# Memory attention with both heads of a half in each visit: five visits in place of ten

## The chip, the cores and the metric

One core of a Trainium2 chip runs the whole program in one launch. The metric is device time in microseconds (us): the kernel before takes 2531.14 us, the median of 3 runs (2531.11 to 2531.54). The engines are named as in the profile: PE is TensorE (PEld its weight loads), DVE is VectorE, ACT is ScalarE, SP is SyncE, whose queue issues the weight transfers. GpSimd (POOL) does next to nothing.

## What is computed

Two transformer blocks in float32 on 256 tokens (S) of width 2048 (D). The second block has three branches: a gated convolution, a latent attention, and the memory attention that this change is about. Cut to that branch:

```python
q = rms_norm(q_raw.reshape(b, s, MEM_HEADS, MEM_HEAD_DIM), qn_g)      # 4 heads of 256
k, v = jnp.split(rms_norm(mem, mem_norm_g) @ w_mem_kv, 2, axis=-1)    # 256 memory tokens
k = rms_norm(k.reshape(b, m, MEM_HEADS, MEM_HEAD_DIM), kn_g)
v = v.reshape(b, m, MEM_HEADS, MEM_HEAD_DIM)
sc = jnp.einsum("bqhd,bmhd->bhqm", q, k, preferred_element_type=jnp.float32) * (MEM_HEAD_DIM ** -0.5)
p = jax.nn.softmax(sc, axis=-1)
mem_y = jnp.einsum("bhqm,bmhd->bqhd", p.astype(v.dtype), v).reshape(b, s, MEM_WIDTH)
o_mem = (mem_y * jax.nn.silu(mem_z)) @ w_mem_out
```

q_raw and mem_z are slices of `h @ w_in`; so are the gates g_conv, g_mla and g_mem, 2048 columns each.

## The kernel before

**Granules.** Nearly all the work is 256 tokens times a weight matrix. A weight matrix is read in chunks of 512 columns, and a chunk in granules of 128x1024 numbers (two tiles of 128 rows). SP brings a granule into one of 8 buffers (`raw`). ACT copies it rounded into `w_hi` (line 1112), DVE subtracts to get the rest, `w_lo` (line 1520); both have 4 buffers (SPL = 4). PE then issues 12 matmuls of 512 columns for it (function `granule`, lines 483 to 485), and its last one counts up `w_used`, for which ACT waits before it writes the same buffer again: ACT's copy of granule n waits for PE's end of granule n - 4, DVE's subtraction for ACT's copy, and PE's granule n for DVE's subtraction (`lo_done`).

**Units.** Work that is no granule (transposes, attention) is a unit: one bank of 128x512 in `bankt`, four in turn, made by `unit`, which waits for `unit_src` (its operand is ready) and `unit_free` (the bank is free) and then counts up `unit_done`. A unit or several side by side, between two granules, are called a visit here.

**Background.** While ACT and DVE work on a unit's result, PE is given granules of chunks that wait for nothing: `background` lists them and `back(k)` lets PE do k of them. Each engine's program is written out in the same order by hand. On ACT and DVE the class `Walk` has the counterpart `W.back(k)`: it splits granules (copy or subtraction) so far ahead that four are ready or under way before the k that PE takes. `lead` is the number split and not yet taken, and each call splits `min(SPL - lead, most)` more before k are taken off it. When PE's k granules complete a chunk, that chunk goes into `finished`, and the next call of `W.back`, or `W.back_end`, first or after its splits runs `take` on it: for a gate chunk ACT then writes the tanh of the product (line 1158) and so frees the accumulator. `W.back_end` runs `take` for what is left and then splits on until four granules of the next chunk are split.

**Memory attention.** It is done in two halves (`h2`) of two heads (`hh`) each, from about 1494 to 1547 us and from about 1591 to 1644 us of the span. A half begins with the chunks `ez` (mem_z) and `eq` (the queries). Then two `ge` chunks, 16 granules, are the background. ACT squares the queries, DVE computes their norms and writes both heads' scaled queries into `stage` (line 2300). For each head there are five steps, each a unit of its own with granules before it: turn the queries (`turn_pair`, which transposes, line 566; ACT writes them to `eqT`, line 1385), scores (line 843; DVE takes the maximum, line 2320, ACT the exponential into `mem_scores`, line 1392), turn the probabilities (line 566; DVE copies them to `mem_probs`, line 2334), product with the values (line 860; DVE scales and gates them into `stage`, line 2343), turn the result (line 566; ACT rounds it into `XH["B"]` in `split_unit`, line 1124, DVE subtracts into `XL["B"]` in `low_part`, line 1614). So a half has ten visits, and the granules before them are 3, 2, 2, 1, 1 and 1, 2, 2, 1, 1. What follows the first half is the second half's `ez` chunk; what follows the second is the `mem_out` chunk.

The first four granules of the next chunk are called granules 17 to 20 in what follows, and the 16 of the background 1 to 16.

Of the kernel before, what the change touches and what calls it, by code (L numbers as in the profile page):

```python
# [29 lines left out]
ALU = mybir.AluOpType  # L30
# [225 lines left out]
def build(nc, ap, out, scratch):  # L256
# [3 lines left out]
    with ExitStack() as ctx:  # L260
# [32 lines left out]
        def area(kb, nkb):  # L293
            return arena[:, int(kb * 256):int((kb + nkb) * 256)]
# [30 lines left out]
        fin_g = area(8, 8)  # L325
        memx = area(28, 16).rearrange("p (t n) -> p t n", t=T)
        memkT = work[:].rearrange("p (h k s) -> p h k s", h=EH, k=2)
        mem_scores, mem_probs = area(38, 2), area(40, 2)
        memv = area(44, 8).rearrange("p (t n) -> p t n", t=T)
        cgt = area(0, 4).rearrange("p (t n) -> p t n", t=T)  # L330
        bgt = area(4, 4).rearrange("p (t n) -> p t n", t=T)
        vT = arena[:, 8 * 256:8 * 256 + 4 * (S + 2)].rearrange("p (k s) -> p k s", k=4)
        cvT = work[:, 0:1024], area(40, 4)
        merged2 = area(16, 16).rearrange("p (k t n) -> p k t n", k=4, t=T)
        silz = area(32, 16).rearrange("p (k t n) -> p k t n", k=4, t=T)
        side2 = area(48, 4).rearrange("p (t n) -> p t n", t=T)
# [16 lines left out]
        squared = area(16, 8).rearrange("p (k t n) -> p k t n", k=2, t=T)  # L353
        ezs = area(32, 4).rearrange("p (t n) -> p t n", t=T)
        eq_squares = area(0, 4).rearrange("p (t n) -> p t n", t=T)
        eqT = area(36, 2).rearrange("p (k s) -> p k s", k=2)

        grow_first, grow = arena[0:GAINS[0][1], 0:P], arena[0:NG - GAINS[0][1], P:2 * P]
        x_squared = area(24, 16).rearrange("p (k t n) -> p k t n", k=4, t=T)
# [106 lines left out]
        def _(pe):  # L466
# [98 lines left out]
            def tr(o, i):  # L565
                return pe.transpose(o, i, ident[0:i.shape[0], 0:i.shape[0]])  # L566
# [81 lines left out]
            for g in range(AKV):  # L648
                for b in range(T):
# [13 lines left out]
                    for u in range(nblk // 4):  # L663
                        def fill(bk, s, u=u):
                            for k in range(4):
                                last = tr(bk[:, k * P:(k + 1) * P], work[:, (4 * u + k) * P:(4 * u + k + 1) * P])
                            return last
# [159 lines left out]
            for h2 in range(2):  # L827
                if h2 == 0:
                    first_mem_gate(next_one("ez"))
                else:  # L830
                    one("ez")
                one("eq")
                background("ge", "ge")
                back(3)
                for hh in range(2):
                    h = 2 * h2 + hh
                    unit(turn_pair)
                    back(2)

                    def fill(bk, s, h=h):  # L840
                        for t in range(T):
                            for k in range(2):
                                last = mm(bk[:, t * 256:(t + 1) * 256], eqT[:, k, t * P:(t + 1) * P], memkT[:, (h + 2) % EH, k, :],
                                          start=(k == 0), stop=(k == 1))
                        return last
                    pe.wait_ge(unit_free, U.at())
                    unit(fill)
                    back(2)

                    def fill(bk, s):  # L850
                        for k in range(4):
                            last = tr(bk[:, k * P:(k + 1) * P], mem_scores[:, k * P:(k + 1) * P])
                        return last
                    unit(fill)
                    back(1)

                    def fill(bk, s, h=h):
                        for t in range(T):
                            for k in range(2):
                                last = mm(bk[:, t * 256:(t + 1) * 256], mem_probs[:, (2 * t + k) * P:(2 * t + k + 1) * P],  # L860
                                          memv[:, k, h * ED:(h + 1) * ED], start=(k == 0), stop=(k == 1))
                        return last
                    unit(fill)
                    back(1)
                    unit(turn_pair)
                    back(1 - hh)
            XS.n += 1
            n, chunks = next((n, cc) for nm, n, cc in SEG if nm == "mem_out")
            for _ in range(n):
# [224 lines left out]
        def _(act):  # L1094
# [277 lines left out]
            for h2 in range(2):  # L1372
                gated()
                W.split_next(SPL - 1)
                act.wait_ge(w_used, W.E.at(this().grans))
                act.activation(eq_squares, acc[W.C.slot(2)][:], ACT.Square).then_inc(squares_done, 1)
                done_chunk()
                W.background(2)
                W.back(3)
                for hh in range(2):  # L1380
                    W.back(2)
                    act.wait_ge(unit_done, W.U.at(1))
                    for k in range(2):
                        g = GCOL["mem_qn_g_2"] + k
                        ins = act.activation(eqT[:, k, :], W.bank()[:, k * S:(k + 1) * S], ACT.Copy, scale=gcol[:, g:g + 1])
                    ins.then_inc(unit_free, 1)
                    skip_units(1)
                    W.back(2)
                    act.wait_ge(act_req, W.R.at(1))
                    for t in range(T):  # L1390
                        o = slice(t * 256, (t + 1) * 256)
                        ins = act.activation(mem_scores[:, o], W.bank()[:, o], ACT.Exp, scale=float(ED) ** -0.5,
                                             bias=sm[:, 16 + t:17 + t], accum_out=sm[:, 24 + t:25 + t])
                    ins.then_inc(act_done, 1)
                    W.R.next()
                    W.back(1)
                    W.back(1)
                    W.back(1 - hh)
                    skip_units(3)
                    split_unit("B", 8 + 4 * h2 + 2 * hh)  # L1400
                W.back_end()
            plain(4)
# [102 lines left out]
        def _(dve):  # L1505
# [774 lines left out]
            for h2 in range(2):  # L2280
# [16 lines left out]
                TT(four[1], four[1], r_two.unsqueeze(2).to_broadcast([P, T, 2]), ALU.mult).then_inc(step, 1)  # L2297
                dve.wait_ge(step, V.next())
                for hh in range(2):
                    ins = TT(stage[:, W.U.slot(4, 5 * hh), :].rearrange("p (t n) -> p t n", t=T), a[:, :, hh * ED:(hh + 1) * ED],  # L2300
                             four[1][:, :, hh:hh + 1].to_broadcast([P, T, ED]), ALU.mult)
                    if hh == 0:
                        ins.then_inc(unit_src, 1)
                        dve.wait_ge(unit_src, SRC.next())
                    else:
                        ins.then_inc(acc_free[W.C.slot(2, -1)], 1)
                        dve.wait_ge(acc_free[W.C.slot(2, -1)], W.C.rounds(2, 1))
                W.background(2)
                W.back(3)
                for hh in range(2):  # L2310
                    if hh:
                        dve.sem_inc(unit_src, 1)
                        SRC.n += 1
                    W.back(2)
                    dve.sem_inc(unit_src, 1)
                    SRC.n += 1
                    W.U.next()
                    W.back(2)
                    dve.wait_ge(unit_done, W.U.at(1))
                    dve.tensor_reduce(sm[:, 16:18], W.bank().rearrange("p (t k) -> p t k", t=T), AX.X, ALU.max, negate=True).then_inc(step, 1)  # L2320
                    dve.wait_ge(step, V.next())
                    TS(sm[:, 16:18], sm[:, 16:18], float(ED) ** -0.5, None, ALU.mult).then_inc(act_req, 1)
                    dve.wait_ge(act_req, REQ.next())
                    dve.wait_ge(act_done, W.R.next())
                    dve.sem_inc(unit_free, 1)
                    W.U.next()
                    dve.sem_inc(unit_src, 1)
                    SRC.n += 1
                    dve.reciprocal(sm[:, 24:26], sm[:, 24:26]).then_inc(step, 1)
                    dve.wait_ge(step, V.next())  # L2330
                    TT(sm[:, 24:26], sm[:, 24:26], r_two, ALU.mult).then_inc(step, 1)
                    dve.wait_ge(step, V.next())
                    dve.wait_ge(unit_done, W.U.at(1))
                    CP(mem_probs, W.bank()).then_inc(unit_free, 1)
                    dve.wait_ge(unit_free, W.U.next())
                    dve.sem_inc(unit_src, 1)
                    SRC.n += 1
                    W.back(1)
                    dve.wait_ge(unit_done, W.U.at(1))
                    b = W.bank()  # L2340
                    ns = stage[:, W.U.slot(4, 1), :].rearrange("p (t n) -> p t n", t=T)
                    for t in range(T):
                        ins = STT(ns[:, t, :], b[:, t * 256:(t + 1) * 256], sm[:, 24 + t:25 + t], ezs[:, t, hh * ED:(hh + 1) * ED],
                                  ALU.mult, ALU.mult)
                    ins.then_inc(unit_free, 1)
                    dve.wait_ge(unit_free, W.U.next())
                    dve.sem_inc(unit_src, 1)
                    SRC.n += 1
                    W.back(1)
                    W.back(1 - hh)  # L2350
                    low_part("B", 8 + 4 * h2 + 2 * hh)
                W.back_end()
            activations()
# [273 lines left out]
```

## Time and profile before

The profiled execution took 2530.99 us, with a span of 2529.2 us between its first and last instruction.

| | PE | DVE | ACT | POOL |
|---|---|---|---|---|
| busy us | 2517.1 | 1545.0 | 1134.5 | 0.2 |
| share of the span | 100% | 61% | 45% | 0% |

The granted TensorE clock is 0.999 of full speed on average, and the 16 DMA engines are busy a little over half of the time. PE's busy time counts a matmul until its modelled end, and matmuls overlap: one is listed with 0.39 us and the next starts 0.23 us after it. So a listed busy time of 100% says that PE is never long without work, not how much time it loses; losses are read from the distance between the starts of matmuls. Rows of the timeline give start, duration, engine, line, operation and tiles; several instructions of one line are merged (x4).

### The profile page before, as it was taken

What the parts mean: (1) busy time and instruction counts of PE and PEld (TensorE: products, weight loads), DVE (VectorE), ACT (ScalarE), POOL (GpSimd) and SP (SyncE); (2) the same over time, 40 slices, a digit from 0 to 9 for tenths busy, and PEclk for the clock granted to TensorE, in tenths of its full rate; (3) what the DMA queues carried; (4) which work ended last, traced back from release to release, by engine and by line L of the source; (5) the groups of instructions that cost most, each with busy time, mean ns of one, the idle gap of its engine ahead of it and who ended that gap; (6) DMA issues with size and microseconds to landing.
All of it is one profiled execution on the core that took longest, in us unless ns stands there. A gap on an engine that the chain in (4) does not pass through costs nothing. (4 is left out here: it accounts for less than half of the span.)

```text
span 2529.2 us, 30214 instructions
## 1 busy us (share of the span) xinstructions
PE 2517.1 (100%) x11622; PEld 2078.1 (82%) x11622; DVE 1545.0 (61%) x2115; ACT 1134.5 (45%) x1441; POOL 0.2 (0%) x4
## 2 busy tenths in 40 slices
PE   9999999999999999999999999999999999999999
PEld 7777778888888888888888888888888888888887
DVE  6666664466556555557556765567557757664554
ACT  5444434444444444443545454434435555544443
POOL 0000000000000000000000000000000000000000
PEclk9999999999999999999999999999999999999999
DMA  9655456566666666655556555565665455556554
GB/s 272 209 167 159 134 165 193 191 213 190 190 183 186 187 191 192 188 187 188 194 195 205 184 183 175 166 185 186 190 188 175 155 171 176 157 182 182 186 190 135
DMA packets 234795, 464.34 MB, mean 184 GB/s; under 512 B 19290, under 2 KB 26112, under 8 KB 234272
## 3 DMA queue, kind: packets, MB, share of 16 engines
q1 hardware_dynamic: 233440, 458.37, 58.2%
q10 hardware_dynamic: 1216, 4.07, 0.5%
q8 instruction: 92, 1.51, 0.2%
q14 instruction: 47, 0.39, 0.0%
HBM read 459.90 MB, written 2.49 MB: 183 GB/s over the span
## 5 line engine op out<-in xcount | busy, mean ns | idle before, releaser
L1520 DVE TENSOR_TENSOR w_lo<-raw,w_hi 128x1024 fp32r<-128x1024 f32 x864 | 1040.8, 1219 | 799.7 <-ACT w_hi L1112 783.2
L1112 ACT ACTIVATE w_hi<-raw 128x1024 fp32r<-128x1024 f32 x864 | 905.1, 1056 | 1132.9 <-PE acc L485 1025.8
L483 PE MATMUL acc<-w_hi,x_hi_A 128*128 128x512 f32 x1880 | 744.6, 396 | 1.6 <-DVE w_lo L1520 1.6
L485 PE MATMUL acc<-w_hi,x_lo_A 128*128 128x512 f32 x1880 | 733.5, 390 | 0.0
L484 PE MATMUL acc<-w_lo,x_hi_A 128*128 128x512 f32 x1880 | 732.7, 390 | 0.0
L483 PE MATMUL acc<-w_hi,x_hi_B 128*128 128x512 f32 (+1 forms) x1216 | 473.2, 389 | 0.0
L485 PE MATMUL acc<-w_hi,x_lo_B 128*128 128x512 f32 (+1 forms) x1216 | 470.2, 387 | 0.0
L484 PE MATMUL acc<-w_lo,x_hi_B 128*128 128x512 f32 (+1 forms) x1216 | 469.8, 386 | 0.0
L483 PEld LDWEIGHTS acc<-w_hi,x_hi_A 128*128 128x128 f32 x1880 | 353.3, 188 | 84.5 <-issue 11.3
L485 PEld LDWEIGHTS acc<-w_hi,x_lo_A 128*128 128x128 f32 x1880 | 353.2, 188 | 74.8
L484 PEld LDWEIGHTS acc<-w_lo,x_hi_A 128*128 128x128 f32 x1880 | 353.6, 188 | 71.0 <-issue 0.5
L483 PEld LDWEIGHTS acc<-w_hi,x_hi_B 128*128 128x128 f32 x1216 | 228.4, 188 | 45.2 <-issue 1.4
L485 PEld LDWEIGHTS acc<-w_hi,x_lo_B 128*128 128x128 f32 x1216 | 228.2, 188 | 45.1
L484 PEld LDWEIGHTS acc<-w_lo,x_hi_B 128*128 128x128 f32 x1216 | 228.4, 188 | 44.0
L784 PE MATMUL acc<-w_hi,x_hi_B 128*128 128x512 f32 x176 | 68.7, 390 | 0.0
L786 PE MATMUL acc<-w_hi,x_lo_B 128*128 128x512 f32 x176 | 68.5, 389 | 0.0
L785 PE MATMUL acc<-w_lo,x_hi_B 128*128 128x512 f32 x176 | 68.5, 389 | 0.0
L784 PE MATMUL banks<-w_hi,x_hi_B 128*128 128x512 f32 x176 | 68.5, 389 | 0.0
L785 PE MATMUL banks<-w_lo,x_hi_B 128*128 128x512 f32 x176 | 68.5, 389 | 0.0
L786 PE MATMUL banks<-w_hi,x_lo_B 128*128 128x512 f32 x176 | 68.5, 389 | 0.0
L2183 DVE TENSOR_TENSOR x_lo_B<-arena,x_hi_B 128x256 fp32r<-128x256 f32 x88 | 31.5, 420 | 12.9 <-ACT x_hi_B L1342 12.8
L786 PEld LDWEIGHTS acc<-w_hi,x_lo_B 128*128 128x128 f32 x176 | 33.0, 188 | 6.9
(268 smaller groups left out, 1277.9 us busy)
## 6 DMA issues: line engine op xcount, KB each, us to landing
raw<-in_w_in_dram SPq DMA_DIRECT2D x376, 512.0 KB, 3.9
raw<-in_w_ffn_gate_dram SPq DMA_DIRECT2D x88, 512.0 KB, 3.9
raw<-in_w_ffn_up_dram SPq DMA_DIRECT2D x88, 512.0 KB, 4.3
raw<-in_w_ffn_down_dram SPq DMA_DIRECT2D x88, 512.0 KB, 4.4
raw<-in_w_out_dram SPq DMA_DIRECT2D x32, 512.0 KB, 4.5
raw<-in_w_mem_kv_dram SPq DMA_DIRECT2D x32, 512.0 KB, 4.4
raw<-in_w_mla_out_dram SPq DMA_DIRECT2D x32, 512.0 KB, 4.4
raw<-in_w_o_dram SPq DMA_DIRECT2D x32, 512.0 KB, 4.6
```

Source lines behind the costliest of these rows:

```text
L483: mm(o, xh, hi[:, k, :], start=(kt == first_k), stop=False)
L484: mm(o, xh, lo[:, k, :], start=False, stop=False)
L485: last = mm(o, xl, hi[:, k, :], start=False, stop=(kt == (last_k or c.kts) - 1))
L784: mm(o[q][t], xh, hi, start=first, stop=False)
L785: mm(o[q][t], xh, lo, start=False, stop=False)
L786: ins = mm(o[q][t], xl, hi, start=False, stop=last)
L1112: ins = act.activation(w_hi[:, s, 0:n], raw[:, r, 0:n], ACT.Copy)
L1520: ins = dve.tensor_tensor(w_lo[:, s, 0:n], raw[:, r, 0:n], w_hi32[:, s, 0:n], ALU.subtract)
L2183: ins = TT(XL["B"][:, b + k, :], ffT[:, o + k, :], XH["B"][:, b + k, :].bitcast(F32), ALU.subtract)
```

## The change

Both heads of a half are done in the same visit at each of the five steps, so a half has five visits of two units each, with 4, 3, 3, 3 and 3 granules in front of them (`MEM_BACK`). For this `mem_scores`, `mem_probs` and `eqT` get a second buffer each, in parts of `arena` that are free then, and the small statistics of the two heads get columns of their own. The reciprocal and its product with the norm are done once for both heads. The units' order on all engines changes with it, also the slots of `stage`. The matrix work is the same.

```diff
+        MEM_BACK = 4, 3, 3, 3, 3
@@ PE
-                back(3)
-                for hh in range(2):
-                    h = 2 * h2 + hh
+                back(MEM_BACK[0])
+                heads = (2 * h2, 2 * h2 + 1)
+                for _ in heads:
                     unit(turn_pair)
-                    back(2)
+                back(MEM_BACK[1])
+                pe.wait_ge(unit_free, U.at())
+                for hh, h in enumerate(heads):
...
-                    pe.wait_ge(unit_free, U.at())
                     unit(fill)
-                    back(2)
...
+                back(MEM_BACK[2])
+                for hh in range(2):
+                    unit(lambda bk, s, hh=hh: turn_four(bk, mem_scores[hh]))
+                back(MEM_BACK[3])
+                for hh, h in enumerate(heads):
...
                     unit(fill)
-                    back(1)
+                back(MEM_BACK[4])
+                for _ in heads:
                     unit(turn_pair)
-                    back(1 - hh)
@@ ACT
-                W.back(3)
+                W.back(MEM_BACK[0])
+                W.back(MEM_BACK[1])
                 for hh in range(2):
-                    W.back(2)
                     act.wait_ge(unit_done, W.U.at(1))
...
-                    W.back(2)
+                W.back(MEM_BACK[2])
+                for hh in range(2):
                     act.wait_ge(act_req, W.R.at(1))
...
-                    W.back(1)
-                    W.back(1)
-                    W.back(1 - hh)
-                    skip_units(3)
+                    skip_units(1)
+                W.back(MEM_BACK[3])
+                W.back(MEM_BACK[4])
+                skip_units(4)
+                for hh in range(2):
                     split_unit("B", 8 + 4 * h2 + 2 * hh)
                 W.back_end()
@@ DVE
+                W.back(MEM_BACK[0])
+                W.back(MEM_BACK[1])
+                dve.sem_inc(unit_src, 2)
...
+                W.back(MEM_BACK[2])
                 for hh in range(2):
...                                             (maximum and scale, head by head)
+                for hh in range(2):
                     dve.wait_ge(act_done, W.R.next())
...
+                for hh in range(2):
                     dve.wait_ge(unit_done, W.U.at(1))
-                    CP(mem_probs, W.bank()).then_inc(unit_free, 1)
+                    CP(mem_probs[hh], W.bank()).then_inc(unit_free, 1)
...
-                    W.back(1)
+                W.back(MEM_BACK[3])
+                for hh in range(2):
                     dve.wait_ge(unit_done, W.U.at(1))
...                                             (scale and gate, L2343)
-                    W.back(1)
-                    W.back(1 - hh)
+                W.back(MEM_BACK[4])
+                for hh in range(2):
                     low_part("B", 8 + 4 * h2 + 2 * hh)
                 W.back_end()
```

## Rows read from the trace of the kernel before

**Rows 1.** The page's section on busy time: engine, us, share, instructions.
```profile
PE 2517.1 (100%) x11622; PEld 2078.1 (82%) x11622; DVE 1545.0 (61%) x2115; ACT 1134.5 (45%) x1441; POOL 0.2 (0%) x4
```
**Rows 2.** Who PE waited for: us in total, times, longest us.
```profile
PE acc L483 <- DVE w_lo L1520: 1.6, 4, 0.6
```
**Rows 3.** Timeline of PE, one granule apart: start us, us, engine, line, instruction.
```profile
1649.78 0.39 PE L483 MATMUL acc<-w_hi,x_hi_B 128*128 128x512 f32 x1
...
1652.50 0.39 PE L483 MATMUL acc<-w_hi,x_hi_B 128*128 128x512 f32 x1
```
**Rows 4.** Timeline of PE: the first two visits of the first half, and its last.
```profile
1501.94 0.60 PE L566 MATMUL banks<-cst,stage 128*128 128x128 f32 x4
1502.30 0.48 PE L483 MATMUL acc<-w_hi,x_hi_A 128*128 128x512 f32 x1
...
1507.87 1.89 PE L843 MATMUL banks<-work,arena 128*128 128x256 f32 x8
1509.41 0.58 PE L483 MATMUL acc<-w_hi,x_hi_A 128*128 128x512 f32 x1
...
1547.18 0.48 PE L483 MATMUL acc<-w_hi,x_hi_A 128*128 128x512 f32 x1
```
**Rows 5.** Timeline of PE: a visit of two transposing units elsewhere in the kernel.
```profile
1803.66 1.03 PE L566 MATMUL banks<-cst,arena 128*128 128x128 f32 x8
1804.45 0.48 PE L483 MATMUL acc<-w_hi,x_hi_A 128*128 128x512 f32 x1
```
**Rows 6.** Timeline of DVE: the queries written to stage, and the split of granule 4.
```profile
1498.87 1.42 DVE L2300 TENSOR_TENSOR stage<-acc,sm 128x512 f32<-128x512 f32 x2
1500.32 1.23 DVE L1520 TENSOR_TENSOR w_lo<-raw,w_hi 128x1024 fp32r<-128x1024 f32 x1
```
**Rows 7.** Timeline of PE and DVE: turning the probabilities, the product with the values.
```profile
1515.05 0.60 PE L566 MATMUL banks<-cst,arena 128*128 128x128 f32 x4
...
1515.76 0.69 DVE L2334 COPY arena<-banks 128x512 f32<-128x512 f32 x1 [2.88 <-PE banks L566]
...
1516.60 2.36 DVE L1520 TENSOR_TENSOR w_lo<-raw,w_hi 128x1024 fp32r<-128x1024 f32 x2
...
1518.24 1.89 PE L860 MATMUL banks<-arena 128*128 128x256 f32 x8
...
1520.17 0.88 DVE L2343 SCALAR_TENSOR_TENSOR stage<-banks,sm,arena 128x256 f32<-128x256 f32 x2 [1.21 <-PE banks L860]
...
1521.19 1.22 DVE L1520 TENSOR_TENSOR w_lo<-raw,w_hi 128x1024 fp32r<-128x1024 f32 x1
```
**Rows 8.** Timeline of ACT, then of DVE, around the last visit of the first half.
```profile
1547.08 1.06 ACT L1112 ACTIVATE w_hi<-raw 128x1024 fp32r<-128x1024 f32 x1 [3.40 <-PE acc L485]
1548.05 1.25 ACT L1158 ACTIVATE arena<-acc,sm 128x512 f32<-128x512 f32 x2
1549.19 0.60 ACT L1124 ACTIVATE x_hi_B<-banks 128x512 fp32r<-128x512 f32 x1
...
1549.90 0.69 DVE L1614 TENSOR_TENSOR x_lo_B<-banks,x_hi_B 128x512 fp32r<-128x512 f32 x1 [0.49 <-ACT x_hi_B L1124]
```
**Rows 9.** Timeline of DVE and PE: PE waits for a split.
```profile
1747.51 2.36 DVE L1520 TENSOR_TENSOR w_lo<-raw,w_hi 128x1024 fp32r<-128x1024 f32 x2
...
1748.80 0.50 PE L483 MATMUL acc<-w_hi,x_hi_A 128*128 128x512 f32 x1 [0.17 <-DVE w_lo L1520]
```
**Rows 10.** Timeline of PE, then a stretch's busy times (PE, PEld, DVE, ACT, POOL), PEclk, DMA share, GB/s.
```profile
279.17 1.95 PE L700 MATMUL banks<-cst,arena 128*128 128x2 f32 x16 [0.25 <-DVEq L1978]
280.98 0.48 PE L483 MATMUL acc<-w_hi,x_hi_A 128*128 128x512 f32 x1
...
282.79 0.63 PE L483 MATMUL acc<-w_hi,x_hi_A 128*128 128x512 f32 x1
283.22 0.63 PE L484 MATMUL acc<-w_lo,x_hi_A 128*128 128x512 f32 x1
...
280.00:285.00 5.00, 5.00 (x22) 4.16 (x23) 3.76 (x4) 0.26 (x2) 0.00 (x0) 0.70 0.55 172
```

More of the change, by code:

```diff
@@ L327, in build @@
         memkT = work[:].rearrange("p (h k s) -> p h k s", h=EH, k=2)
-        mem_scores, mem_probs = area(38, 2), area(40, 2)
+        mem_scores, mem_probs = (area(38, 2), area(2, 2)), (area(40, 2), area(42, 2))
         memv = area(44, 8).rearrange("p (t n) -> p t n", t=T)
@@ L355, in build @@
         eq_squares = area(0, 4).rearrange("p (t n) -> p t n", t=T)
-        eqT = area(36, 2).rearrange("p (k s) -> p k s", k=2)
+        eqT = tuple(area(kb_, 2).rearrange("p (k s) -> p k s", k=2) for kb_ in (36, 0))
         grow_first, grow = arena[0:GAINS[0][1], 0:P], arena[0:NG - GAINS[0][1], P:2 * P]
@@ L833, in _, with fill @@
                 background("ge", "ge")
-                back(3)
-                for hh in range(2):
-                    h = 2 * h2 + hh
+                back(MEM_BACK[0])
+                heads = (2 * h2, 2 * h2 + 1)
+                for _ in heads:
                     unit(turn_pair)
-                    back(2)
-                    def fill(bk, s, h=h):
+                back(MEM_BACK[1])
+                pe.wait_ge(unit_free, U.at())
+                for hh, h in enumerate(heads):
+                    def fill(bk, s, h=h, hh=hh):
                         for t in range(T):
                             for k in range(2):
-                                last = mm(bk[:, t * 256:(t + 1) * 256], eqT[:, k, t * P:(t + 1) * P], memkT[:, (h + 2) % EH, k, :],
+                                last = mm(bk[:, t * 256:(t + 1) * 256], eqT[hh][:, k, t * P:(t + 1) * P], memkT[:, (h + 2) % EH, k, :],
                                           start=(k == 0), stop=(k == 1))
                         return last
-                    pe.wait_ge(unit_free, U.at())
                     unit(fill)
-                    back(2)
[L850 to L854, printed above, removed]
-                    back(1)
-                    def fill(bk, s, h=h):
+                back(MEM_BACK[2])
[3 more added lines that the diff above has]
+                for hh, h in enumerate(heads):
+                    def fill(bk, s, h=h, hh=hh):
                         for t in range(T):
                             for k in range(2):
-                                last = mm(bk[:, t * 256:(t + 1) * 256], mem_probs[:, (2 * t + k) * P:(2 * t + k + 1) * P],
+                                last = mm(bk[:, t * 256:(t + 1) * 256], mem_probs[hh][:, (2 * t + k) * P:(2 * t + k + 1) * P],
                                           memv[:, k, h * ED:(h + 1) * ED], start=(k == 0), stop=(k == 1))
@@ L863, in _ @@
                     unit(fill)
-                    back(1)
+                back(MEM_BACK[4])
+                for _ in heads:
                     unit(turn_pair)
-                    back(1 - hh)
             XS.n += 1
@@ L1384, in _ @@
                         g = GCOL["mem_qn_g_2"] + k
-                        ins = act.activation(eqT[:, k, :], W.bank()[:, k * S:(k + 1) * S], ACT.Copy, scale=gcol[:, g:g + 1])
+                        ins = act.activation(eqT[hh][:, k, :], W.bank()[:, k * S:(k + 1) * S], ACT.Copy, scale=gcol[:, g:g + 1])
                     ins.then_inc(unit_free, 1)
                     skip_units(1)
-                    W.back(2)
+                W.back(MEM_BACK[2])
+                for hh in range(2):
                     act.wait_ge(act_req, W.R.at(1))
                     for t in range(T):
-                        o = slice(t * 256, (t + 1) * 256)
-                        ins = act.activation(mem_scores[:, o], W.bank()[:, o], ACT.Exp, scale=float(ED) ** -0.5,
-                                             bias=sm[:, 16 + t:17 + t], accum_out=sm[:, 24 + t:25 + t])
+                        o, k = slice(t * 256, (t + 1) * 256), 2 * hh + t
+                        ins = act.activation(mem_scores[hh][:, o], W.bank()[:, o], ACT.Exp, scale=float(ED) ** -0.5,
+                                             bias=sm[:, 16 + k:17 + k], accum_out=sm[:, 24 + k:25 + k])
                     ins.then_inc(act_done, 1)
                     W.R.next()
-                    W.back(1)
-                    W.back(1)
-                    W.back(1 - hh)
-                    skip_units(3)
+                    skip_units(1)
[3 more added lines that the diff above has]
+                for hh in range(2):
                     split_unit("B", 8 + 4 * h2 + 2 * hh)
@@ L2299, in _ @@
                 for hh in range(2):
-                    ins = TT(stage[:, W.U.slot(4, 5 * hh), :].rearrange("p (t n) -> p t n", t=T), a[:, :, hh * ED:(hh + 1) * ED],
+                    ins = TT(stage[:, W.U.slot(4, hh), :].rearrange("p (t n) -> p t n", t=T), a[:, :, hh * ED:(hh + 1) * ED],
                              four[1][:, :, hh:hh + 1].to_broadcast([P, T, ED]), ALU.mult)
@@ L2307, in _ @@
                         dve.wait_ge(acc_free[W.C.slot(2, -1)], W.C.rounds(2, 1))
+                dve.sem_inc(unit_src, 1)
+                SRC.n += 1
                 W.background(2)
-                W.back(3)
-                for hh in range(2):
[L2311 to L2320, printed above, removed]
+                W.back(MEM_BACK[0])
+                W.back(MEM_BACK[1])
+                dve.sem_inc(unit_src, 2)
+                SRC.n += 2
+                W.U.next(2)
+                W.back(MEM_BACK[2])
+                for hh in range(2):
+                    dve.wait_ge(unit_done, W.U.at(1 + hh))
+                    most = sm[:, 16 + 2 * hh:18 + 2 * hh]
+                    dve.tensor_reduce(most, W.bank(hh).rearrange("p (t k) -> p t k", t=T), AX.X, ALU.max, negate=True).then_inc(step, 1)
                     dve.wait_ge(step, V.next())
-                    TS(sm[:, 16:18], sm[:, 16:18], float(ED) ** -0.5, None, ALU.mult).then_inc(act_req, 1)
+                    TS(most, most, float(ED) ** -0.5, None, ALU.mult).then_inc(act_req, 1)
                     dve.wait_ge(act_req, REQ.next())
+                for hh in range(2):
                     dve.wait_ge(act_done, W.R.next())
@@ L2328, in _ @@
                     SRC.n += 1
[L2329 to L2332, printed above, removed]
+                dve.reciprocal(sm[:, 24:28], sm[:, 24:28]).then_inc(step, 1)
+                dve.wait_ge(step, V.next())
+                both = sm[:, 24:28].rearrange("p (h t) -> p h t", h=2)
+                TT(both, both, r_two.unsqueeze(1).to_broadcast([P, 2, T]), ALU.mult).then_inc(step, 1)
+                dve.wait_ge(step, V.next())
+                for hh in range(2):
                     dve.wait_ge(unit_done, W.U.at(1))
-                    CP(mem_probs, W.bank()).then_inc(unit_free, 1)
+                    CP(mem_probs[hh], W.bank()).then_inc(unit_free, 1)
                     dve.wait_ge(unit_free, W.U.next())
@@ L2337, in _ @@
                     SRC.n += 1
-                    W.back(1)
+                W.back(MEM_BACK[3])
+                for hh in range(2):
                     dve.wait_ge(unit_done, W.U.at(1))
-                    b = W.bank()
-                    ns = stage[:, W.U.slot(4, 1), :].rearrange("p (t n) -> p t n", t=T)
+                    ns = stage[:, W.U.slot(4, 2), :].rearrange("p (t n) -> p t n", t=T)
                     for t in range(T):
-                        ins = STT(ns[:, t, :], b[:, t * 256:(t + 1) * 256], sm[:, 24 + t:25 + t], ezs[:, t, hh * ED:(hh + 1) * ED],
+                        k = 24 + 2 * hh + t
+                        ins = STT(ns[:, t, :], W.bank()[:, t * 256:(t + 1) * 256], sm[:, k:k + 1], ezs[:, t, hh * ED:(hh + 1) * ED],
                                   ALU.mult, ALU.mult)
```

## The prediction

> **What bounds the kernel now.** I read the busy table first: PE works all through the span, DVE for 61% and ACT for 45% of it [rows 1]. The list of PE's waits comes next: after the start it waited for a split four times, 1.6 us in all [rows 2]. So the time is PE's, and what PE does or loses goes straight into the end; DVE and ACT matter only where PE comes to a granule whose split isn't done. A listed matmul of 0.39 us says little about PE's pace, so I read starts: twelve matmuls, one granule, take 1652.50 - 1649.78 = 2.72 us, 0.227 each [rows 3].
>
> Then I looked at the stage. In the first half PE goes from the start of the first visit, 1501.94, to the first matmul behind the last, 1547.18, in 45.24 us [rows 4]. Thirteen granules of that are 35.36 us. The ten visits with their joints are the other 9.88 us, with about 0.09 more, because the interval behind a visit's return is longer than 0.227: 9.97 us. None of it is a long wait: the half runs at PE's pace. The second half has the same pattern 97 us later.
>
> **What the merging saves on PE.** The units are the same, twenty of them. Only the joints between units and granules become fewer. A single transposing unit starts the next granule after 1502.30 - 1501.94 = 0.36 us, a score or value unit after 1509.41 - 1507.87 = 1.54 us [rows 4]. Six and four of these are 8.32 us, so ten visits pay 1.65 us for joints, 0.16 each. A visit of two transposing units elsewhere takes 1804.45 - 1803.66 = 0.79 us [rows 5], 0.07 more than twice 0.36. So a new visit of transposes costs 0.79 us and a joint of 0.12 (the cheaper kind), three of them 2.73. The kernel has no two score units side by side; I take 3.10 us (twice 1.54 and a little) and a joint of 0.21 (the dearer kind), two of them 6.62. Sum 9.35, **saved 0.6 us a half**, 1.2 us in all. The bounds: 0, if the joint inside a visit costs as much as the one saved, and 5 x 0.16 = 0.8 a half.
>
> By the Trainium skill (TensorE: Matmul & The Clock Gate, "Architectural detail") PE pulls weight loads ahead of matmuls in flight. By that a joint would cost nothing and the merging would save nothing, 1.2 us less than my sum; the joints in the rows say otherwise, so I keep them.
>
> **What it does to the splits.** This is the part that decides. I walk through `lead`. Three granules are split when the background begins. Before, the calls 3, 2, 2, 1, 1, 1, 2, 2, 1, 1, 0 leave it at 1, 2, 2, 3, 3, 3, 2, 2, 3, 3, 4: at the last visit all of granules 17 to 20 are split. After, the calls 4, 3, 3, 3, 3 leave 0, 1, 1, 1, 1: at visits 2 to 5 **one** granule is ready behind the visit, the next must come out of DVE after it has served both heads. DVE and ACT work off their programs in order, so behind DVE's wait for a unit stands every later subtraction, and PE waits for these. Let V be the start of a visit on PE. PE needs the second granule behind it at V + visit + 2.72 + joint, which is V + 0.79 + 2.72 + 0.10 = V + 3.61 behind transposes and V + 3.10 + 2.72 + 0.20 = V + 6.02 behind the matmul units.
>
> Visit 1 (now behind granule 4): both queries are in stage at 1500.29 as before. Granule 4 is split at 1500.32 + 1.23 = 1501.55, and PE, which used to turn off at 1501.94, needs it then [rows 4, 6]: 0.4 us to spare. Cost nothing; behind this cover each 0.1 us of lateness would be paid in full.
>
> Visit 2 (scores): between it and visit 3 lie 3.1 + 8.2 us, and maximum, scale and exponential of both heads need about 5. Nothing is late.
>
> Visit 3 (probabilities): the copy starts 0.71 us behind the visit and takes 0.69, a semaphore round and the next start take 1516.60 - 1516.45 = 0.15 [rows 7]. So: 0.71 + 0.69 + 0.15 + 0.69 + 0.15 = V + 2.39 begins the split of granule 12, + 1.23 = V + 3.62. From a split's end to PE's start are 0.06 us (1747.51 + 1.23 to 1748.80) [rows 9]: V + 3.68 against 3.61. I take **0.1 us a half**, bounds 0 and 0.3.
>
> Visit 4 (values): line 2343 starts 1.93 us behind the visit for the first head [rows 7], so 1.93 + 1.55 = V + 3.48 for the second; + 0.88 + 0.14 + 1.23 + 0.06 = V + 5.79 against 6.02. Covered, by 0.2 us; bounds 0 and 0.3.
>
> Visit 5 (results), behind granule 16: granule 17 is ready, 18 is not. `W.back_end` stands behind both heads' `split_unit`, and the second `ge` chunk is finished only now, so ACT has its tanh to do first as well. Before, that tanh and the split of granule 20 lay ahead of the single unit [rows 8]. The chain now: first bank turned, ACT starts at 0.71 (as DVE's copy does), + 0.60 copy + 0.11 + 0.69 subtraction on DVE + 0.15 request for the second head = 2.26; ACT's second copy frees ACT after 0.5 (its instructions overlap by 0.1): 2.76; two tanh 1549.19 - 1548.05 = 1.14: 3.90; copy of granule 18, 1.06: 4.96; DVE 0.03 + 1.23, and 0.06 to PE: V + 6.28 [rows 7 to 9]. PE needs it at V + 3.61. **A stall of 2.7 us**, and 0.1 for the long first interval behind it: 2.8 us in each half. The bounds: 1.6 if ACT started as soon as it could and the joints overlapped, or the tanh lay elsewhere; 3.3 with another semaphore round in each of three steps. Behind it granules 19 and 20 come out of DVE every 1.2 us, faster than PE's 2.72, so it is paid once. SP's transfers are issued on DVE's subtractions; they get 3 us later with 8 buffers of 2.72 us each and their queue is not the bound. In the second half `mem_out` asks for the last split before granule 20, which is behind it on DVE anyway.
>
> Sum a half: -0.6 + 0.1 + 2.8 = +2.3 us; two halves +4.6. The profiled execution would go from 2530.99 to 2535.6; it stands 0.15 under the median, so the median of runs becomes 2535.7.
>
> **The clock.** A stall can cost more than itself. At 279.17, after a wait of 0.25 us, PE did 16 matmuls of two columns, 1.81 us until the next dense matmul at 280.98. From 282.4 on matmuls start 0.43 us apart, which is 1.2 GHz, and the granted clock is 0.70 in that stretch of 5 us [rows 10]: 0.30 x 5 x 2 = 3.0 us at half speed, about 1.6 us lost with its tail. Apart from the start no other lull of the trace is as long, and the clock is full in all other stretches. The two new stalls are longer than that lull and emptier, so each may bring the same. One row can't give a rate; I take somewhat under one half for each.
>
> By the Trainium skill (TensorE: Matmul & The Clock Gate, "Why this matters for your kernels") gaps in which PE idles between bursts of matmuls bring the clock down; by that rule taken for both stalls the time would be 2538.9.
>
> **Rivals and chances.**
> - Forecast, 0.37: both stalls and one fall of the clock in the typical run, 2535.7 + 1.6 = **2537.3 us**.
> - Both stalls, no fall, 0.30: 2535.7, with 0.8 us either way from the bounds; one time in four of this case (0.08) it ends above 2536.2.
> - Both stalls and two falls, 0.17: 2535.7 + 3.2 = 2538.9.
> - The other side, not slower, 0.10: the stall at visit 5 doesn't come about, because ACT or DVE has split granule 18 before it serves the heads. It decides at V + 3.61: a split done by then costs nothing. For it speaks only that the splitting has run ahead everywhere so far; against it, that `back(3)` with lead 1 splits up to granule 17. It gives 2531.1 - 1.2 + 0.2 = 2530.1.
> - Further stalls, 0.06: visits 1, 3 and 4 have less to spare than computed, since a wait inside a visit delays each: 0.4 us each, 3 visits, 2 halves, 2.4 on top of 2537.3: 2539.7. For it speak the margins of 0.4, 0.0 and 0.2 us.
>
> About 0.2%, 5.1 us, is what a measurement of this kernel can tell from no change; it ends at 2536.2. Slower: 0.37 + 0.17 + 0.06 + 0.08 = 0.68, less 0.08 for a forecast case whose stalls are at their lower bounds: 0.60. Faster by 0.2% needs more than the joints hold: 0.01. Same: 0.39. For the range I leave out the tenth with no stall and half of the further stalls: 2534.0 to 2539.4.
>
> **What would show it.** In PE's timeline: five visits a half; the joints' saving as 9.35 us of visits instead of 9.97; two waits of L483 for w_lo L1520 of about 2.7 us, one granule behind the fifth visit of each half, with nothing to speak of elsewhere in the halves. On ACT, behind the fifth visit, the order L1124, L1124, L1158 x2, L1112. Behind a stall, matmuls 0.43 us apart and a granted clock under 1 where the clock fell. What would make it wrong: granule 18 split before the fifth visit, or a first matmul behind visits 1, 3 or 4 that waits.

## The result

The changed kernel takes 2537.89 us, the median of 10 runs (2536.24 to 2539.98), against 2531.59 us (2531.11 to 2531.86) for ten runs of the kernel before. The ratio is 1.0026, with a 95% interval of 1.0018 to 1.0034: slower by 6.3 us. Forecast were 2537.3 us and a range of 2534.0 to 2539.4. The spread is part of the result: before's ten runs lie within 0.8 us, these within 3.7.

The profiled execution, 2536.24 us, is the fastest of the ten, and its span is 2534.5 us. Its page, busy times as in [rows 1]:

```profile
span 2534.5 us, 30207 instructions
...
PE 2517.4 (99%) x11622; PEld 2078.0 (82%) x11622; DVE 1544.1 (61%) x2111; ACT 1133.8 (45%) x1441; POOL 0.2 (0%) x4
```

The work is the same; the 5.3 us more of span are not in PE's busy time, which grew by 0.3. Who PE waited for (us in total, times, longest), first over the whole span, as in [rows 2], then for 1480 to 1660 us alone:

```profile
PE acc L484 <- DVE w_lo L1519: 6.6, 6, 2.5
...
PE acc L484 <- DVE w_lo L1519: 5.0, 2, 2.5
```

Two new waits hold 5.0 us, one in each half. Here is the first in PE's timeline, with the fifth visit ahead of it (matmuls between left out):

```profile
1546.15 1.03 PE L567 MATMUL banks<-cst,stage 128*128 128x128 f32 x8
1546.94 0.48 PE L484 MATMUL acc<-w_hi,x_hi_A 128*128 128x512 f32 x1
...
1549.54 0.39 PE L486 MATMUL acc<-w_hi,x_lo_A 128*128 128x512 f32 x1
1552.42 0.50 PE L484 MATMUL acc<-w_hi,x_hi_A 128*128 128x512 f32 x1 [2.50 <-DVE w_lo L1519]
1552.76 0.39 PE L485 MATMUL acc<-w_lo,x_hi_A 128*128 128x512 f32 x1
```

One granule (17) goes through, then 2.88 us lie between two starts that should be 0.23 apart: 2.65 us lost, and 0.11 more on the first interval after it. What PE waited for is seen on ACT and DVE, the same stretch, to be compared with [rows 8]:

```profile
1546.79 0.60 ACT L1121 ACTIVATE x_hi_B<-banks 128x512 fp32r<-128x512 f32 x1 [10.95 <-PE banks L567]
1548.34 0.60 ACT L1121 ACTIVATE x_hi_B<-banks 128x512 fp32r<-128x512 f32 x1 [0.95 <-DVEq L1602]
1548.83 1.26 ACT L1155 ACTIVATE arena<-acc,sm 128x512 f32<-128x512 f32 x2
1549.97 3.90 ACT L1109 ACTIVATE w_hi<-raw 128x1024 fp32r<-128x1024 f32 x4
...
1547.49 0.69 DVE L1613 TENSOR_TENSOR x_lo_B<-banks,x_hi_B 128x512 fp32r<-128x512 f32 x1 [4.80 <-ACT x_hi_B L1121]
1549.04 0.69 DVE L1613 TENSOR_TENSOR x_lo_B<-banks,x_hi_B 128x512 fp32r<-128x512 f32 x1 [0.86 <-ACT x_hi_B L1121]
1551.14 4.63 DVE L1519 TENSOR_TENSOR w_lo<-raw,w_hi 128x1024 fp32r<-128x1024 f32 x4 [1.41 <-ACT w_hi L1109]
```

ACT rounds the first head's result, waits for DVE's request, rounds the second's, does the gate's tanh, and only then copies granule 18 (1549.97). DVE subtracts it from 1551.14, and PE starts at 1552.42, which is 6.27 us behind the visit. ACT had stood idle for 10.95 us before the visit: the splits could have been done then.

### The profile page after: what moved, and what is told of

It is laid out like the page before. It is cut to its first block and busy times, and to the rows that moved or that the text cites. A ratio compares the mean times of both kernels' runs of the same rounds, so it can differ in the third digit from the quotient of the medians.

```text
span 2534.5 us, 30207 instructions
## 1 busy us (share of the span) xinstructions
PE 2517.4 (99%) x11622; PEld 2078.0 (82%) x11622; DVE 1544.1 (61%) x2111; ACT 1133.8 (45%) x1441; POOL 0.2 (0%) x4
## 5 line engine op out<-in xcount | busy, mean ns | idle before, releaser
L486 PEld LDWEIGHTS acc<-w_hi,x_lo_B 128*128 128x128 f32 x1216 | 228.2, 188 | 45.4
L786 PEld LDWEIGHTS banks<-w_lo,x_hi_B 128*128 128x128 f32 x176 | 33.0, 188 | 6.9
```

What stands on the lines that cost most here:

```text
L486: last = mm(o, xl, hi[:, k, :], start=False, stop=(kt == (last_k or c.kts) - 1))
L786: mm(o[q][t], xh, lo, start=False, stop=False)
```

## The experiments

Lines of a kernel here are those of its own file. Each was timed beside the kernel before on the same chip: 2531.64 us there in the first four, 2531.48 in the last three, 27 runs each (within 2530.6 and 2532.9).

**The changed kernel once more.**

> The changed kernel itself, once more, for its spread and one more profile. Theory A (two stalls of 2.75 us behind the fifth visits, net of 0.17 us a half that the merging saves, and in each run 0, 1 or 2 falls of TensorE's clock at 1.6 us each): 2536.8 us plus 0, 1.6 or 3.2, median about 2538; runs in steps, and where the profile's execution is above 2537.5 its PE timeline has matmuls 0.43 us apart behind a stall. Theory B (no clock falls; the runs above 2537 are a general spread): the profile shows the full clock there in an execution above 2537.5 too.

Median 2537.99 us of 11 runs, 2536.48 to 2538.68: four runs at 2536.48 to 2536.62, one at 2537.04, six at 2537.99 to 2538.68. The profiled execution took 2538.06 us (span 2536.3). Its second stall, in PE's timeline, then the stretches around it (busy of PE, PEld, DVE, ACT, POOL, then PEclk, DMA share, GB/s):

```profile
1652.32 0.50 PE L484 MATMUL acc<-w_hi,x_hi_B 128*128 128x512 f32 x1 [2.47 <-DVE w_lo L1519]
...
1653.60 0.43 PE L486 MATMUL acc<-w_hi,x_lo_B 128*128 128x512 f32 x1
1653.83 0.63 PE L484 MATMUL acc<-w_hi,x_hi_B 128*128 128x512 f32 x1
1654.26 0.63 PE L485 MATMUL acc<-w_lo,x_hi_B 128*128 128x512 f32 x1
...
1645.00:1650.00 5.00, 4.84 (x26) 3.74 (x24) 1.38 (x2) 2.37 (x5) 0.00 (x0) 1.00 0.33 116
1650.00:1655.00 5.00, 2.69 (x9) 2.21 (x10) 3.97 (x4) 3.77 (x4) 0.00 (x0) 0.88 0.27 79
1655.00:1660.00 5.00, 5.00 (x18) 3.93 (x18) 1.89 (x2) 1.24 (x2) 0.00 (x0) 0.78 0.86 294
```

From 1653.83 on, eight matmuls start 0.43 us apart instead of 0.23, at 1.2 GHz, and the granted clock is 0.88 and 0.78. That is 8 x 0.20 = 1.6 us, and this execution is 1.8 us longer than the other profiled one, which has the same two stalls, and the full clock behind both. So theory B, which wanted the full clock in this execution, is out. That the other upper runs are falls of the clock too is argued from where they lie; they have no trace.

**The splits done ahead.** In both halves, on ACT and on DVE; `W.ahead(n)` splits the next n granules at once:

```diff
                 W.back(MEM_BACK[4])
                 skip_units(4)
+                W.ahead(2)
                 for hh in range(2):
                     split_unit("B", 8 + 4 * h2 + 2 * hh)
@@ DVE
                 W.back(MEM_BACK[4])
+                W.ahead(2)
                 for hh in range(2):
                     low_part("B", 8 + 4 * h2 + 2 * hh)
+                if h2:
+                    activations()
                 W.back_end()
-            activations()
@@ PE, mem_out
-                        if g == c.grans - 1:
+                        if g == c.grans - 2:
                             pe.wait_ge(x_split, XS.n)
```

> ACT and DVE split granules 18 and 19 before they serve the fifth visit (in the second half the signal that mem_out's last granules wait for is given ahead of the last splits, and waited for one granule earlier). Theory A: both stalls go, and with them the falls of the clock: before's time less 2 x 0.2 us, that is 0.4 us under before, with a spread as small as before's (under 1 us). Theory B: the stalls go, but the spread of 3 to 4 us stays. Theory C (the joints hold 0.6 us a half, as the prediction's sum had it): 1.2 us under before.

Median 2531.43 us, 0.2 under before, 11 runs within 2530.81 and 2532.17. Both stalls are gone, and so is the wide spread: these runs lie within 1.4 us, before's 27 within 2.0. Its waits have before's one row again [rows 2]:

```profile
PE acc L484 <- DVE w_lo L1520: 1.6, 4, 0.6
```

Theory A's 0.4 us and the measured 0.2 can't be told apart at this spread. Against theory C's 1.2 us speak the medians, though the interval of the ratio, 0.9990 to 1.0008, alone would leave room for it; PE's timeline decides. Counted like before's 9.97 us, the five visits take 9.80 and 9.82 us in the two halves, the small wait behind the third visit included, and theory C's sum would have 9.35 and 0.1. The merged visits by themselves bring next to nothing.

**The tanh behind the copy of granule 18.** On ACT only:

```diff
                     split_unit("B", 8 + 4 * h2 + 2 * hh)
+                W.ahead(1)
                 W.back_end()
```

> On ACT the copy of granule 18 is put before the gate's tanh; all else as in the changed kernel. Theory A: the chain behind the fifth visit is shorter by the tanh, 1.14 us, so the stall is 1.6 us a half: 2536.8 - 2.3 = 2534.5 without a fall of the clock, and falls are rarer than at 2.7 us, so the median is 2534.5 to 2536. Rival (DVE's serving of two heads in turn, not ACT's tanh, sets the end of the chain): no change, 2536.8 to 2538.

Median 2534.65 us (2534.14 to 2535.11). The interval at the stall is 1.74 us in place of 2.88, so 1.14 us are gone, to the hundredth the two tanh that were moved. Its ACT timeline:

```profile
1548.75 0.60 ACT L1121 ACTIVATE x_hi_B<-banks 128x512 fp32r<-128x512 f32 x1 [0.95 <-DVEq L1603]
1549.25 1.05 ACT L1109 ACTIVATE w_hi<-raw 128x1024 fp32r<-128x1024 f32 x1
1550.20 1.26 ACT L1155 ACTIVATE arena<-acc,sm 128x512 f32<-128x512 f32 x2
```

ACT's order sets the chain's end; the rival is out. And the runs are close together again, within 1.0 us: none of the 11 lies as far up as a fall of 1.6 us would put it, and in the profiled one the granted clock is 1.00 behind both stalls.

**A longer stall.** On ACT, four copies of constants to places that nobody reads any more:

```diff
                     split_unit("B", 8 + 4 * h2 + 2 * hh)
+                for k in (0, 2, 36, 38):
+                    act.activation(area(k, 2), cst[:, 0:512], ACT.Copy)
                 W.back_end()
```

> ACT copies four times 128x512 constants to spare places between the heads' results and the gate's tanh, in both halves: the stall gets about 4 x 0.5 = 2.0 us longer, 4.7 us a half. Theory A: 2536.8 + 4.0 = 2540.8 without falls; at such a stall the clock falls nearly always, so 2 x 1.6 more, median 2543 to 2544, and the profile shows matmuls 0.43 us apart behind both stalls. Theory B (no falls): 2541 to 2542, clock full in the profile.

Median 2544.75 us (5 runs, 2544.16 to 2545.43), a little over theory A's 2543 to 2544. The stall's interval is 4.96 us, 2.08 more than before the edit. PE behind the first stall:

```profile
1554.01 0.79 PE L484 MATMUL acc<-w_hi,x_hi_A 128*128 128x512 f32 x1 [4.57 <-DVE w_lo L1521]
1554.60 0.63 PE L485 MATMUL acc<-w_lo,x_hi_A 128*128 128x512 f32 x1
1555.03 0.63 PE L486 MATMUL acc<-w_hi,x_lo_A 128*128 128x512 f32 x1
```

The clock has fallen already when PE starts again, and matmuls stay 0.43 us apart until 1559.30, behind the second stall until the window read ends at 1661.8. From the return of the fifth visit, 1546.46, to the next half's first visit, 1608.42, are 240 matmuls, and they take 7.56 us more than their pace; in the changed kernel's first profile, without a fall, the same 240 take 2.94 more (1546.94 to 1604.28). Of the 4.62 between them 2.08 is the longer stall, so this fall costs 2.5 us, not 1.6. The five runs lie within 1.3 us; no steps show at this length.

**One half only.** `W.ahead(2)` on ACT and DVE as above, under `if h2 == 0:`, and nothing else.

> Granules 18 and 19 are split ahead in the first half only; the second half is as in the changed kernel, so there is one stall of 2.65 us. Theory A (the stalls add up, and each brings a fall of the clock in about half of the runs): before + 2.5 = 2534.1 without a fall, 2535.7 with one, runs in these two groups and none above 2536.5. Rival (the loss isn't bound to the two stalls one by one): 2537 or more, or no change.

Median 2535.25 us (11 runs): three at 2533.61 to 2534.07, eight at 2534.91 to 2535.80. Two groups, near the places forecast, though the upper one holds more than half. The profiled execution, 2533.92, is of the lower group and has one wait of 2.5 us and the full clock behind it; the upper group has no trace, and the gap of 0.84 us between the groups is less than the spread of the kernel before. That a stall brings its own 2.5 us is shown, that it brings its own chance of a fall is argued.

**Both heads asked for at once.** On DVE:

```diff
+                for _ in range(2):
+                    ask_high()
                 for hh in range(2):
-                    low_part("B", 8 + 4 * h2 + 2 * hh)
+                    low_part("B", 8 + 4 * h2 + 2 * hh, asked=True)
```

> At the fifth visit DVE asks ACT for both heads' rounded copies at once, in place of asking for the second after it has subtracted the first; all else as in the changed kernel. Theory A (the chain's term of 0.6 + 0.1 + 0.7 + 0.15 for the first head is mostly taken off ACT's path): ACT's second copy starts about 0.5 us behind its first in place of 1.55, the stall shrinks by 1.0 to 1.65 us, 2 us under the changed kernel without a fall: 2534.8, and falls of the clock are rare. Rival (granule 18's subtraction waits for DVE's own second head, which isn't earlier): under 0.5 us gained.

Median 2534.59 us (2533.93 to 2535.23), forecast 2534.8. ACT's timeline:

```profile
1546.77 1.09 ACT L1121 ACTIVATE x_hi_B<-banks 128x512 fp32r<-128x512 f32 x2 [10.95 <-PE banks L567]
1547.74 1.27 ACT L1155 ACTIVATE arena<-acc,sm 128x512 f32<-128x512 f32 x2
1548.88 3.91 ACT L1109 ACTIVATE w_hi<-raw 128x1024 fp32r<-128x1024 f32 x4
```

The tanh starts 0.97 us behind the first copy in place of 2.04 (1548.83 - 1546.79), and the stall's interval is 1.83 us in place of 2.88. So handing one head after the other between the two engines was worth 1.05 us of the stall. The runs lie within 1.3 us, and the granted clock of the profiled one is 1.00 behind both stalls: no fall of the clock shows here either.

**Other numbers in front.** Merged visits, with 7 (as 4 and 3), 3, 2, 2 and 2 granules before them:

```diff
-        MEM_BACK = 4, 3, 3, 3, 3
+        MEM_BACK = 4, 3, 3, 2, 2, 2
@@ PE, and in the same way ACT and DVE; the later indices go up by one
                 back(MEM_BACK[0])
+                back(MEM_BACK[1])
```

> Merged visits with 7, 3, 2, 2, 2 granules in front of them, the first 7 as two calls of 4 and 3: a visit with 2 in front has 2 split granules behind it, not 1. Theory A: at the fifth visit granules 17 and 18 are ready, the chain of 6.3 us ends where PE comes to granule 19 (0.79 + 2 x 2.72 + 0.1 = 6.33 us), so no stall of over 0.1 us and no fall of the clock there; the small stall behind the third visit (0.15 us) goes too: 0.6 us under before, and the profile has no wait for w_lo in the halves. Rival (the granules put in front of the first visit are missed elsewhere, so a new wait opens behind visit 1 or 2): more than 1 us over before.

Median 2530.98 us (2530.27 to 2531.80), 0.5 us under before, ratio 0.9999 with an interval of 0.9990 to 1.0008: no difference that this comparison can prove, but both stalls are gone, and the one behind the third visit too. PE's waits for splits are before's 1.6 us. The last copy of a granule on ACT ahead of the visit is at 1537.48; granule 19 comes in time by a hair, with an interval of 0.29 us where 0.23 is the pace.

## Why the prediction was right, point by point

**The stall behind the fifth visit: right.** The chain was summed to V + 6.28 us from six rows of before; it ended at V + 6.27. Single terms were off by up to 0.08 and cancelled: the first copy began at 0.64, not 0.71, and DVE's subtraction began 0.11 us behind the end of ACT's copy (1549.97 + 1.06, to 1551.14), not 0.03. The stall came out as 2.65 us with 0.11 behind it, for 2.7 and 0.1. Three of the runs take single terms out of that sum: the tanh (1.14 us), the hand-over between heads (1.05 us) and the missing split itself (all).

**The counts of `lead`: right.** This step decided the sign. Visits that wait on DVE with k granules in front have 4 - k split ones behind them; with 2 in front the stalls are gone, in a kernel that is otherwise the changed one.

**The saving on PE: mis-sized.** The forecast was 0.6 us a half, visits of 9.35 in place of 9.97 us, with visit 3's 0.1 us of waiting counted apart. The five visits take 9.79 in the first half, and 0.15 of that is visit 3's wait; in the run with other numbers in front, where this wait is gone, they take 9.63. So merging saved 0.3 us a half. The failed term is the 3.10 us for two score or value units and the joint of 0.21 saved there. PE's timeline after; the last two rows are read in narrower windows:

```profile
1513.65 3.61 PE L845 MATMUL banks<-work,arena 128*128 128x256 f32 x16
1516.91 0.58 PE L484 MATMUL acc<-w_hi,x_hi_A 128*128 128x512 f32 x1
1517.33 0.40 PE L485 MATMUL acc<-w_lo,x_hi_A 128*128 128x512 f32 x1
...
1514.94 0.81 PE L845 MATMUL banks<-work,arena 128*128 128x256 f32 x3
...
1516.45 0.81 PE L845 MATMUL banks<-work,arena 128*128 128x256 f32 x3
```

Sixteen matmuls take 3.26 us to the next start, and the long interval behind them, 0.42, is the same as behind eight. So a single unit is 1.54 + 0.19 = 1.73 us and a pair 3.26 + 0.19 = 3.45, twice as much. The seventh to ninth matmul, across the border of the two units, take the same 0.81 us as the last three, one start every 0.216. The last of them starts at 1516.88, only 0.03 ahead of the granule's first. What I read as a joint is this last matmul's time, shown one row late, and is not saved by merging. Transposes save a little: 2 x (0.36 + 0.12) against 0.79 + 0.10, some 0.07 us a pair. The rest of the 0.3 is no joint at all. In the kernel before, the sixth visit stands only one granule behind the fifth and came late, 0.31 us behind the last matmul and then 0.41 us long, 0.13 us more than the others:

```profile
1525.69 0.39 PE L485 MATMUL acc<-w_hi,x_lo_A 128*128 128x512 f32 x1
1526.00 0.66 PE L566 MATMUL banks<-cst,stage 128*128 128x128 f32 x4
1526.41 0.48 PE L483 MATMUL acc<-w_hi,x_hi_A 128*128 128x512 f32 x1
```

For the score and value units, what the Trainium skill says of weight loads (TensorE: Matmul & The Clock Gate, "Architectural detail"), by which merging saves nothing, came nearer than my sum; the transposes did save a little. That weight loads pulled ahead are the reason, no run here shows.

**Visit 3: right in size.** 0.1 us was forecast. The intervals at the start of granule 12 are 0.26 and 0.34, together 0.15 us over the pace:

```profile
1528.95 0.50 PE L484 MATMUL acc<-w_hi,x_hi_A 128*128 128x512 f32 x1
1529.29 0.40 PE L485 MATMUL acc<-w_lo,x_hi_A 128*128 128x512 f32 x1
```

Visits 1, 2 and 4 cost nothing, as computed; the rival of further stalls didn't occur.

**The sum.** The stalls are 2.76 and 2.74, the visits, with visit 3's wait, 9.79 and 9.85 in place of 9.97, so -0.18 and -0.12: 5.2 us, and the profiled span grew by 5.3. The forecast without a fall was 4.6; most of the 0.6 that it was short is the saving that wasn't there.

**The clock: right in kind, and near in size and rate.** Of both sets of runs of the changed kernel, 21, five lie at 2536.24 to 2536.62 and one each at 2536.84 and 2537.04; twelve lie at 2537.73 to 2538.68, and two at 2539.03 and 2539.98. Read as none, one and two falls, that is 16 falls behind 42 stalls. With one stall, eight of 11 runs are in the upper group. Together it is 24 of 53, the "somewhat under one half" of the prediction, but the two counts lie apart, and whether that is chance stays open. The median, 6.3 us over before, is 5.2 of stalls and visits and, by that reading, 1.1 of the clock. The forecast of 6.2 over before was 4.6 and a whole fall of 1.6: that it came within 0.1 is luck, as one term was 0.6 too small and the other 0.5 too large.

The price of 1.6 us was taken from [rows 10] and is that of the fall seen at 1653.83, but at its own place the fall of [rows 10] costs less. In the profiled executions of the three kernels with the tanh moved, the heads asked at once and the longer stall, the granted clock there is 1.00. From the 16 small matmuls to the return behind the lull they take 6.88 or 6.89 us (in the last one 279.53 to 286.41), where the kernel before takes 7.82 (279.17 to 286.99). That is 0.94 us and not 1.6, largely because PE, at the full clock, comes to the next unit before DVE has released it:

```profile
284.71 0.71 PE L708 MATMUL banks<-arena 128*128 128x128 f32 x4 [0.39 <-DVEq L1995]
```

So the kernel before isn't free of this spread either, and part of a difference below 1 us between two medians may come from it.

**What stays open.** The slack of 0.4 us at the first visit wasn't tried out. That the upper groups are falls of the clock is shown in one execution of the changed kernel and argued from the steps for the others, with one stall as with two. Why one stall of 2.65 us brings a fall and the next doesn't, no run here tells.

## What to carry to other kernels

Where one engine gives another a fixed number of pieces of filler work between visits, the numbers in front of a visit are also the numbers missing behind it: with four buffers, 3 in front leave 1 ready behind, and the engine that serves the visit must produce the next within that one piece. So before merging visits, count what is ready behind each and sum the serving engines' chain in their program order, with everything that has become due at the same place (here a tanh of another chunk). A joint is worth what PE's starts show when the unit is doubled, not what the interval behind a single unit shows.

## What the runs showed that was not expected

- Stalls of 1.5 or 1.6 us (22 runs, two such stalls in each) left no sign of a fall of TensorE's clock, neither in the two profiles nor as a step between the runs. Stalls of 2.65 us brought one in 24 of 53 cases, by the runs' groups. Stalls of 4.7 us brought one in both places of the one execution profiled, at 2.5 us behind the first in place of 1.6. Shortening both stalls from 2.65 to 1.5 us so gave back more than their length: 3.3 us between the medians for 2.3 us of stall.
- The fall need not come with the stall's end. In the profiled execution of the changed kernel once more, PE had run six matmuls at full pace for 1.5 us before they slowed to 0.43 us apart; behind the stall of 4.7 us they were slow from the start.
